# Token selection from logits of the turned residual, and attention scores in alternating row halves, in a hybrid encoder layer

## The diff under test

Three things change. The router no longer works on `h2`: TensorE turns the residual itself (`x1T`), half of it before the last part of the output projection, and multiplies it with router weights that carry the norm's gain and scale; the row's norm factor and a bias made from the shift come in when the logits are formed. The selection counts, for each of four values, how many beat it, in one go for groups and experts; `ids` is built from places within an expert for up to four tiles of each expert (64 columns, not 24), and the counts of tiles, the table of tiles and the places of the results (`pos`) follow it, after the first gathered tile. `h2` is made by GpSimd, ScalarE and, for the last tile, VectorE; GpSimd's parts of the first tile's gate weights go to VectorE, VectorE's part of the up weights to GpSimd; later tiles look their column of `ids` up in the table. The score products of attention alternate between the two kv heads, which lie in partitions 0 to 63 and 64 to 127, and write to two banks in turn.

```diff
             load_in(0, 0, 0)
             load_in(0, 0, 1)
             load_in(1, 1, 0)
+            load_down(0, 0)
+            sp.wait_ge(h2_pool, TT - 1)
+            sp.wait_ge(h2_dve, 1)
             load_in(1, 1, 1)
-            load_down(0, 0)
 
             def tile_loads(s, q, e, before):
                 sp.wait_ge(chunk_used, gate_done(s - 2))
@@ -696,9 +729,9 @@
                     sp.wait_ge(chunk_used, down_done(s - 3))
                 load_down(before, 1 - q)
 
+            for s in (2, 3):
+                tile_loads(s, s % 2, s, s - 1)
             last_pair = load_last_pair(sp)
-            for s in (2, 3):
-                tile_loads(s, s % 2, expert(s), expert(s - 1))
             with sp.Fori(2, last_pair + 1) as i:
                 for q in range(2):
                     s = i * 2 + q
...
-                for n in range(A_HEADS // 2):
-                    name = f"score{b}.{n}"
-                    wait_bank(pe, name)
-                    for h in (2 * n, 2 * n + 1):
-                        at, j = h // PAIRS * A_HD, h % PAIRS
-                        mm = pe.matmul(bank(name)[:, (h % 2) * SEQ:(h % 2 + 1) * SEQ],
-                                       rot[at:at + A_HD, 1 + j, b * P:(b + 1) * P],
-                                       rot[at:at + A_HD, 0, r * SEQ:(r + 1) * SEQ],
-                                       start=True, stop=True)
-                    mm.then_inc(psum_full, 1)
+                for n in range(2):
+                    names = [f"score{b}.{n}", f"score{b}.{n + 2}"]
+                    for name in names:
+                        wait_bank(pe, name)
+                    for i in range(2):
+                        for kv, name in enumerate(names):
+                            j = 2 * n + i
+                            mm = pe.matmul(bank(name)[:, i * SEQ:(i + 1) * SEQ],
+                                           rot[kv * A_HD:(kv + 1) * A_HD, 1 + j, b * P:(b + 1) * P],
+                                           rot[kv * A_HD:(kv + 1) * A_HD, 0, r * SEQ:(r + 1) * SEQ],
+                                           start=True, stop=True)
+                            if i == 1:
+                                mm.then_inc(psum_full, 1)
 
             def mlstm_scores(u):
...
             wait_emptied(pe, "mT3")
             for j in range(4):
                 widen(("upm", j), m_parts)
-            for h in range(2):
-                for j in range(4):
-                    if h == 0:
...
-            for t in range(TT + 1):
-                if t < TT:
-                    pe.wait_ge(h2_ready, t + 1)
-                    for h in range(2):
-                        transposes(f"h2T{t}.{h}", [h2[:, t, (4 * h + n) * P:(4 * h + n + 1) * P]
-                                                   for n in range(4)])
-                if t >= 1:
-                    name = f"logit{t - 1}"
-                    wait_bank(pe, name)
-                    wait_emptied(pe, f"h2T{t - 1}.1")
-                    product(name, bank(name, 20), lambda k: h2T[:, (t - 1) % 2, k, :],
-                            lambda k: router_w[:, k, :], KD)
-
+            def router_shift():
+                wait_bank(pe, "shiftw")
+                pe.wait_ge(router_landed, 16 * 2)
+                product("shiftw", bank("shiftw", 20)[0:REQS, :], lambda k: modT[:, 6 + k // 4, k % 4, :],
+                        lambda k: router_w[:, k, :], KD)
+
...
+            def turn_x1(t, h):
+                wait_emptied(pe, f"wo{t}.{h}")
+                transposes(f"x1T{t}.{h}", [xbuf[:, t, (4 * h + n) * P:(4 * h + n + 1) * P] for n in range(4)])
+
+            def route_half(r, h):
+
+                for g in range(4):
+                    mm = pe.matmul(bank(f"router{r}")[g * QUAD:(g + 1) * QUAD, 0:SEQ], scaled_w[:, r, 4 * h + g, :],
+                                   x1T[:, 4 * h + g, r * SEQ:(r + 1) * SEQ], start=(h == 0), stop=(h == 1))
+                return mm
+
+            def sum_logits(r):
+                name = f"logits{r}"
+                wait_bank(pe, name)
+                wait_emptied(pe, f"router{r}")
+                for t in range(TPR):
+                    mm = pe.matmul(bank(name)[:, t * 20:(t + 1) * 20],
+                                   router_parts[:, r * SEQ + t * P:r * SEQ + (t + 1) * P], lc["pick"],
+                                   start=True, stop=True)
+                mm.then_inc(psum_full, 1)
+
+            router_shift()
+            for j in range(4):
+                pe.wait_ge(merged_ready, 2 * j + 2)
+                tokens_out(("wo0", j), [f"wo{t}.0" for t in range(TT)], merged)
+                if j == 0:
+                    spread_shift()
+            for j in range(4):
+                if j == 3:
+                    for t in range(TT):
+                        turn_x1(t, 0)
+                tokens_out(("wo1", j), [f"wo{t}.1" for t in range(TT)], merged)
+
+            turn_x1(0, 1)
+            turn_x1(1, 1)
+            pe.wait_ge(weights_scaled, 1)
+            wait_emptied(pe, "x1T3.0")
+            for r in range(REQS):
+                wait_bank(pe, f"router{r}")
+                route_half(r, 0)
+            turn_x1(2, 1)
+            turn_x1(3, 1)
+            wait_emptied(pe, "x1T1.1")
+            route_half(0, 1).then_inc(psum_full, 1)
+            wait_emptied(pe, "x1T3.1")
+            route_half(1, 1).then_inc(psum_full, 1)
+            pe.wait_ge(late_landed, 16)
+            for r in range(REQS):
+                sum_logits(r)
 
...
-            pe.matmul(bank(name, 80), lc["ones"], chosen_before, start=True, stop=False)
-            mm = pe.matmul(bank(name, 64), lc["tri"], route[:, 128:192], start=False, stop=True)
+            pe.matmul(bank(name, 64), lc["trim"], chosen, start=True, stop=False)
+            mm = pe.matmul(bank(name, 64), lc["ones"], chosen_upto, start=False, stop=True)
             mm.then_inc(psum_full, 1)
 
             name = "ids"
             wait_bank(pe, name)
+            pe.wait_ge(hot_tiles_ready, 1)
             for n in range(2 * TT):
-                pe.wait_ge(hot_slots_ready, 2 * n + 2)
-                mm = pe.matmul(bank(name, 2 * MAX_PAIRS), hot_place[n], hot_tile[n], start=(n == 0),
+                pe.wait_ge(hot_places_ready, n + 1)
+                mm = pe.matmul(bank(name, IDS_W), hot_place[n], hot_tile[:, n, :], start=(n == 0),
                                stop=(n == 2 * TT - 1))
             mm.then_inc(psum_full, 1)
...
             turn_x(0, 0, 1)
             pe.wait_ge(xT_dve, 1)
-            pe.wait_ge(pool_low, 1)
+            pe.wait_ge(dve_low, 1)
             expand_chunk(0, 0, 0, 0, 0)
             pe.wait_ge(xT_dve, 2)
+            pe.wait_ge(dve_low, 2)
+            expand_chunk(0, 0, 0, 1, 1)
+            pe.wait_ge(pool_low, 1)
+            expand_chunk(0, 0, 1, 0, 2)
             pe.wait_ge(pool_low, 2)
-            expand_chunk(0, 0, 0, 1, 1)
-            pe.wait_ge(dve_low, 1)
...
@@ -1332,29 +1416,41 @@
                     if (h, j) < (1, 2):
                         next_high((f"wo{h}", j))
 
+            def empty_x1(t, h):
+                wait_full(act, f"x1T{t}.{h}")
+                act.activation(x1T[:, 4 * h:4 * h + 4, t * P:(t + 1) * P],
+                               bank(f"x1T{t}.{h}").rearrange("p (k t) -> p k t", t=P), ACT.Copy).then_inc(act_emptied, 1)
+
+            def square_x1(t):
+                wait_emptied(act, f"wo{t}.1")
+                ins = act.activation(sqjunk1, xbuf[:, t, :], ACT.Square, accum_out=small[:, 40 + t:41 + t])
+                link(ins)
+
             for t in range(TT):
-                wait_emptied(act, f"wo{t}.1")
-                link(act.activation(sqjunk, xbuf[:, t, :], ACT.Square, accum_out=small[:, 40 + t:41 + t]))
-                act.activation(small[:, 44 + t:45 + t], small[:, 40 + t:41 + t], ACT.Sqrt, scale=1.0 / D,
-                               bias=eps[:, 0:1]).then_inc(x1_root, 1)
-            for t in range(TT):
-                for h in range(2):
-                    wait_full(act, f"h2T{t}.{h}")
-                    if t >= 2:
-                        wait_full(act, f"logit{t - 2}")
-                    act.activation(h2T[:, t % 2, 4 * h:4 * h + 4, :],
-                                   bank(f"h2T{t}.{h}").rearrange("p (k t) -> p k t", t=P),
-                                   ACT.Copy).then_inc(act_emptied, 1)
+                empty_x1(t, 0)
+            square_x1(0)
...
+            empty_x1(0, 1)
+            empty_x1(1, 1)
+            for t in range(1, TT):
+                square_x1(t)
+            act.activation(small[:, 44:48], small[:, 40:44], ACT.Sqrt, scale=1.0 / D, bias=eps[:, 0:1]
+                           ).then_inc(x1_root, 1)
+            act.wait_ge(rstd_ready, 1)
+            for t in range(TT - 1):
+                act.wait_ge(u_ready, TT + t + 1)
+                act.activation(u_rows[:, t, :], u_rows[:, t, :], ACT.Copy, scale=rstd[:, t:t + 1]).then_inc(v_ready, 1)
+
```

(212 more changed lines are left out.)

301 lines of the change are left out of this document (153 added, 148 removed).

## What the kernel has to compute

```python
def encoder_layer(x, c, ada_w, ada_b, norm1_g, w_in, conv_w, ...):
    mod = jax.nn.silu(c) @ ada_w + ada_b
    sh1, sc1, g1, sh2, sc2, g2 = jnp.split(mod[:, None, :], 6, axis=-1)
    h = rms_norm(x, norm1_g) * (1 + sc1) + sh1
    proj = h @ w_in
    ...
    attn = windowed_gqa(q, k, v, attn_sink)            # 8 heads of 64, 2 kv heads
    ...
    hm = (h_fw + h_bw).transpose(0, 2, 1, 3)           # bidirectional mLSTM, 4 heads of 128
    ...
    merged = bg[..., :D_MODEL] * (attn @ w_up_attn) + bg[..., D_MODEL:] * (mlstm_out @ w_up_mlstm)
    x = x + g1 * (merged @ w_out)
    h2 = rms_norm(x, norm2_g) * (1 + sc2) + sh2
    x = x + g2 * hier_moe(h2, rg_w, rg_b, re_w, re_b, w_gate, w_up, w_down)

def hier_moe(h, rg_w, rg_b, re_w, re_b, w_gate, w_up, w_down):   # 16 experts, D 1024, D_EXPERT 512
    g_logits = (t @ rg_w).astype(F32) + rg_b.astype(F32)
    g_prob = jax.nn.softmax(g_logits, axis=-1)
    grp = jnp.argmax(g_logits, axis=-1)
    p_grp = jnp.take_along_axis(g_prob, grp[:, None], axis=-1)
    e_logits = ((t @ re_w).astype(F32) + re_b.astype(F32)).reshape(-1, N_GROUPS, EXPERTS_PER_GROUP)
    e_in_grp = jnp.take_along_axis(e_logits, grp[:, None, None], axis=1)[:, 0]
    top_v, top_i = lax.top_k(e_in_grp, TOP_K)
    top_w = jax.nn.softmax(top_v, axis=-1) * p_grp
    ...
    for e in range(N_EXPERTS):
        he = jax.nn.silu(t @ w_gate[e]) * (t @ w_up[e])
        out = out + dense_w[:, e:e + 1] * (he @ w_down[e])
```

## Where the time went without the edit

| what | value |
|---|---|
| median of three runs | 852.57 us (851.3 to 854.39) |
| profiled execution, its own time | 853.12 us |
| profiled execution, span | 851.3 us |
| PE busy | 741.4 us, 87% of the span |
| DVE busy | 513.2 us, 60% |
| POOL busy | 415.7 us, 49% |
| ACT busy | 384.9 us, 45% |
| DMA, mean over the span | 231 GB/s |
| chain that ended last | PE 45%, POOL 19%, issue 11%, DVE 9%, POOLq 8%, DMA 4% |

### Its profile

How to read it: one execution, slowest core, us unless ns; L and a number is a source line. 1 busy time by engine, 2 the same in 40 slices (tenths; PEclk the granted TensorE clock), 3 DMA queues, 4 the chain that set the end, 5 groups by cost and what they waited for, 6 DMA issues and landing times.

```text
span 851.3 us, 10032 instructions
## 1 busy us (share of the span) xinstructions
PE 741.4 (87%) x3748; PEld 595.2 (70%) x3748; DVE 513.2 (60%) x641; ACT 384.9 (45%) x454; POOL 415.7 (49%) x167
## 2 busy tenths in 40 slices
PE   2889999989999999979997339999999999999920
PEld 1666777767888888868886337777778777787720
DVE  0435544350654456794237555888888878888827
ACT  3322222313425324423214226677767677777513
POOL 0422332333423223356731432878877887887740
PEclk9899999989999999999996559999999999999975
DMA  8949565447332232272318617999999999996353
GB/s 329 306 119 366 158 199 175 153 169 222 90 88 75 62 87 75 80 281 99 99 50 333 284 49 300 365 377 393 405 391 376 396 383 374 397 389 263 123 198 147
DMA packets 78026, 196.31 MB, mean 231 GB/s; under 512 B 13366, under 2 KB 46302, under 8 KB 71336
## 3 DMA queue, kind: packets, MB, share of 16 engines
q1 hardware_dynamic: 66368, 160.51, 52.1%
q0 software_dynamic: 5680, 21.81, 7.2%
q10 hardware_dynamic: 5944, 13.52, 4.3%
HBM read 179.00 MB, written 16.83 MB: 230 GB/s over the span
## 4 chain that ended last, share of the span: by engine, by line
PE 45%; POOL 19%; issue 11%; DVE 9%; POOLq 8%; DMA 4%; ACT 1%; SPq 1%; DVEq 0%; ACTq 0%
PE psum L723 31%; POOL up_low L2119 11%; POOLq L2138 8%; POOL down_low L2119 5%; PE psum L799 3%; DMA slots<-ada_w 2%; PE psum L781 2%; POOL inout L2114 2%; PE psum L948 2%; PE psum L715 2%; PE psum L893 1%; DMA front_ring<-w_in 1%; PE psum L928 1%; PE psum L809 1%; PE psum L907 1%
## 5 line engine op out<-in xcount | busy, mean ns | idle before, releaser
L2060 POOL TENSOR_TENSOR low_ring<-front_ring,high_ring 128x1024 fp32r<-128x1024 f32 x52 | 127.6, 2455 | 258.9 <-ACT high_ring L1176 258.9
L1176 ACT ACTIVATE high_ring<-front_ring 128x1024 fp32r<-128x1024 f32 x52 | 55.0, 1058 | 206.5 <-PE psum L723 143.1
L723 PE MATMUL psum<-chunk_high,xsT_low 128*128 128x512 f32 x264 | 107.3, 407 | 9.7 <-POOL up_low L2119 5.3
L1350 ACT ACTIVATE chunk_high<-front_ring 128x2048 fp32r<-128x2048 f32 x48 | 91.7, 1915 | 47.9 <-DVE inout L1968 24.3
L723 PE MATMUL psum<-h_low,high_ring 128*128 128x512 f32 x296 | 111.9, 396 | 0.0
L723 PE MATMUL psum<-chunk_high,xsT_high 128*128 128x512 f32 x264 | 104.0, 394 | 0.0
L2119 POOL TENSOR_TENSOR down_low<-front_ring,chunk_high 128x2048 fp32r<-128x2048 f32 x16 | 90.7, 5668 | 15.5 <-ACT chunk_high L1350 15.5
L723 PE MATMUL psum<-h_high,low_ring 128*128 128x512 f32 x232 | 94.9, 409 | 3.1 <-DVE h_low L1542 2.7
L723 PE MATMUL psum<-h_high,high_ring 128*128 128x512 f32 x232 | 91.2, 393 | 0.0
L1956 DVE TENSOR_TENSOR down_low<-front_ring,chunk_high 128x2048 fp32r<-128x2048 f32 x16 | 58.3, 3646 | 29.0 <-ACT chunk_high L1350 29.0
L1350 ACT ACTIVATE chunk_high<-slots 128x2048 fp32r<-128x2048 f32 x32 | 61.1, 1913 | 27.9 <-PE psum L1014 14.6
(11 more groups left out here) (294 smaller groups left out, 1557.3 us busy)
## 6 DMA issues: line engine op xcount, KB each, us to landing
front_ring<-w_down SPq DMA_DIRECT2D x16, 2048.0 KB, 11.5
front_ring<-w_in SPq DMA_DIRECT2D x34, 512.0 KB, 5.7
xbuf<-ada_w SPq DMA_DIRECT2D x32, 512.0 KB, 4.7
slot<-w_gate SPq DMA_DIRECT2D x8, 2048.0 KB, 11.4
slots<-w_up SPq DMA_DIRECT2D x8, 2048.0 KB, 10.5
slots<-w_gate SPq DMA_DIRECT2D x8, 2048.0 KB, 11.3
front_ring<-w_up SPq DMA_DIRECT2D x8, 2048.0 KB
y_rows<-inout ACTq DMA_DIRECT2D x16, 512.0 KB, 10.9
```

The lines of the kernel that those rows point to most:

```text
L723: mm = pe.matmul(out, lhs(a, k), rhs(b, k), start=(start and k == 0 and a == 1), stop=(stop and k == count - 1 and (a, b) == (0, 0)))
L1176: act.activation(dst, src.rearrange("p (k n) -> p k n", k=KD), ACT.Copy).then_inc(high_ready, 1)
L1350: act.activation(chunk_high[place], raw_chunk(q, which, j), ACT.Copy).then_inc(chunk_split, 1)
L2060: pool.tensor_tensor(low, src, high.bitcast(F32), ALU.subtract).then_inc(low_ready, 1)
```

## Measured

Run time went down by 1.3%.

The changed kernel took 842.21 us (median of four, 840.58 to 843.68) beside 853.21 us for the kernel before: a ratio of 0.987, 95% interval 0.984 to 0.990. It is faster, by 11 us where 21.6 us were forecast. Timed once more later, beside other runs of the kernel before (median 856.25), it took 840.46 us, a ratio of 0.982 (0.979 to 0.985): 15.8 us less.

What follows compares the result with a forecast made beforehand. The prediction took the route from the output projection to the first gathered tile as alone setting the end: 852.6 - 20 (earlier gather) - 3 (scores) + 1 (table read) = 830.6 us, predicted as 831 us, range 819 to 843.

Steps and rivals of the forecast that it cites:

- an earlier first gather: At the first expert tile: the gather starts near 480 us instead of 500.3, a gain of 20 us.
- the scores: In attention: 2.96 us per token tile, half gone if products on opposite row halves overlap, 4 to 6 us; 3 counted.
- a table that GpSimd now reads: Before each later gather: the column read is mostly hidden in GpSimd's 1.59 us idle time; 1 us added.
- The route from the output projection to the first expert tile: From VectorE's last additions to the first gather: it alone sets the end; logits near 464 us, `ids` near 476 us.
- the landing of the last store of `h2`: Before the first gather: 8 us instead of the earlier 16.5 us, with three of five weight blocks landed by then.
- the last row block of `h2`: Before the first gather: `h2` rows are made on ScalarE and GpSimd until about 472 us, then stored to HBM.
- the selection: From logits to `ids`: about 15 dependent VectorE operations and two matmul rounds, near 12 us instead of 23.5.
- Turns and small products in TensorE's stream: Ahead of VectorE's last additions: turns of half the residual and the shift's small products make them 5 to 6 us later.
- The expert stage: Behind the first gather: it passes on the 20 us gain of the earlier gather.
- The strongest way to the other side: Table read costs GpSimd 3.5 us in each of 14 tiles, `h2` stores land at 500 us: 877 us; chance of slower 0.06.

## Looking back

### Why the prediction had the direction right and the gain too large

**What the change was worth.** The kernel was forecast to go from 852.6 to 831 us. It took 842.2 us beside 853.2, and 840.5 us beside 856.3 when timed again. That it is faster holds in both; the gain was 11.0 and 15.8 us, not 21.6. Three terms carried the forecast: 20 us for an earlier first gather, 3 us for the scores, and 1 us back for a table that GpSimd now reads.

**The route from the output projection to the first expert tile: right mechanism, the store mis-sized.** The forecast let the gather start 29 us after VectorE's last additions, with `ids` and the rows of `h2` in HBM nearly together. It started 38.7 us after them (445.9 to 484.5 us in the profile), where it was 54.6 us before. The step that failed is the landing of the last store of `h2`, taken as 8 us because three of five weight blocks would be in by then. That was nearly so (two were in, and the third landed 0.7 us after the store's issue), yet the store took 15.05 us. This is the main cause of the small gain. Two blocks of 2 MB were still to come, one of them issued 0.5 us ahead of the store by the change itself, and this block landed at 482.7 us, 1.3 us before the store. While the store was under way the DMA engines moved 379 GB/s, about 5.7 MB, which I estimate to be those two blocks and the stores. With three of the five weight blocks held back, the last three stores landed in 3.0 us each; when the blocks were released ahead of the gather, the gather took 12.3 us instead of 4.3 and nothing was won. With the blocks held until the gather had landed, and VectorE's counts moved out of the way of the first tile, the gather started 29.7 us after the last additions, and the kernel took 835.15 us, beside 840.46 for the changed kernel on the same chip. So of the missing gain 5.3 us came back. Its ratio to the kernel before, 0.975 (0.972 to 0.978), is the one that the forecast had (831 over 852.6), but for a kernel with two further changes: that is luck. The forecast had the price of a store from a median of four in the profile before, 16.5 us, off the path there. The stores there took 10.4 to 20.2 us, the last one 20.2. The forecast then discounted the median without a row that showed a store landing sooner. "DMA: Bandwidth & Descriptors" of the Trainium skill, section "Issuing engines are not separate DMA queues", says that transfers started by different engines run on the same 16 DMA engines and interleave. The traces agree: across SyncE's weight loads GpSimd's stores took 11.1 to 15.2 us and a gather 12.3 us, and clear of them 3.0 and 4.3 us.

**Two further microseconds on that route: GpSimd's new work.** The forecast had the last row block of `h2` ready about 21 us after the last additions; its store was issued after 23.1 us, 2.05 us after GpSimd had nothing else to do. VectorE makes that block behind part of the selection, and its operations on two SBUF operands stood still while GpSimd added the shift to the rows: 1.84 us for 128x80 elements, ending with GpSimd's operation, and 2.53 us for 128x320, where a row of the same shape just before took 0.49 us. The forecast counted about 15 operations and 12 us for the selection and missed whom they would run beside: it took 18.0 us, from 456.4 to 474.4 us. By the rows about 6 us of this are such standing (an estimate from rows of the same or a similar shape). Most of it was hidden by the late store. No run took GpSimd's additions away, so this cause is read from the rows and not tried. The change also removed such a wait: before it, the selection's second operation took 4.42 us for 128x16 elements, from 476.04 to 480.46 us, beside two weight parts on GpSimd that ended at 480.43 us.

**The stream ahead of it: adds and gains both a little larger.** Turns and small products in TensorE's stream were put at 5 to 6 us. With the old score order kept, the stretch from the first scores to the last additions grew by 7.4 us. The work was sized well, at 5.0 us; the other 2.4 us are a wait that the forecast left out, ahead of the first small product, for VectorE to finish the merge. The scores were put at 3 us for the chance that row halves don't overlap. They do: 0.96 us for each token tile, 3.7 us in all, and the kernel before with only the new score order had a ratio of 0.993 (0.991 to 0.995). It is a third of the scores' time, not half. "TensorEngine Tiling (Array Packing)" of the Trainium skill, section "Key Properties", says that different tiles can execute weight loads and matmuls in parallel; the traces agree, as far as 2.00 us against 2.96 goes.

**The expert stage: not passed on in full.** The forecast let the stage pass the earlier start on, less 1 us for reading a table before each gather. The read is free: with it taken out the stage took 349.6 us, with it 349.8. But the stage is 3.3 us longer than before the change (346.5 us). Tile 4 came 22.2 us after tile 3, since TensorE waited 3.08 us for its rows: the two gathers behind the first pair had become code of their own ahead of GpSimd's loop, and the loop's first gather, which starts 1.93 us after the row ahead of it and not 0.84 us, now served a tile whose rows were due. It also took 2.28 us and not 0.98 us, beside a VectorE part that ran from 547.05 to 549.33 us. With the old loop put back (and no table read) its first gather had the same 1.94 us ahead of it, but served tile 2; the step from tile 3 to tile 4 was 19.6 us and the stage 347.7 us. Why a first pass is slower was not tried, and 1.2 us of the stage stay unexplained.

**The sum.** In the profiles the last additions start 0.2 us later (7.4 us added, 3.7 us of scores gained, and 3.4 to 4 us from a faster stretch ahead of the scores that the change does not touch), the route is 16.1 us shorter and the expert stage 3.3 us longer: 12.5 us of span. Without the chance lead the change is worth about 9 us by these profiles; the two timings, 11 and 15.8 us, lie above that, and what makes up the difference is not settled. Against the forecast, by the same profiles: the store took 7 us more and was issued 2 us later, the stream added 2 us more, the expert stage lost 3.3 us where 1 us was counted, and the scores gave 0.7 us more.

**The strongest way to the other side** was stores that land only at 500 us and a table read that outlasts GpSimd's idle time, with 877 us. The first was the right danger, but the store landed at 484.0 us. The second did not occur: the read was put at 3.5 us, which no run shows; its rows on GpSimd's sequencer run from 539.02 to 539.67 us in the loop's first pass, 0.65 us, while GpSimd was still busy with a weight part until 543.79 us.

### What to carry to other kernels

When a change takes compute off a path, look for the transfers that will be last there, and price each by a row that shows it under the traffic it will then meet: here a 512 KB store took 3 us alone and 15 us across the last two blocks, 4 MB, of prefetched weights, one of them issued at the same moment. Hold back prefetches that nobody needs yet until the small transfer on the path has landed, the one after it included, and check that the engines' orders let the earlier start through. Count what the held blocks cost later: here one step of the expert stage grew from 15.3 to 17.6 us. Before moving small VectorE operations beside long GpSimd ones, look for short rows that end exactly when a GpSimd row ends.

### What the runs showed of the hardware

- A VectorE operation with two SBUF inputs can stand for all of a running GpSimd operation, and of the next one: a scan of 128x16 elements took 9.35 us from 483.04 us, with GpSimd's two operations running from 483.37 to 492.33 us. The scan's row starts 0.33 us before the first of them and stood all the same. A subtraction of 128x512 elements with one PSUM input ran unhindered beside the same GpSimd work (two took 1.29 us from 486.31 us, in the run with the counts moved). "SBUF — State Buffer" of the Trainium skill, section "SBUF: two separate sides", calls the port pair that both engines share an exclusive lock, held for the whole instruction; VectorE operations with two SBUF inputs take part in it when GpSimd's operation reads SBUF. The trace agrees.
- It also goes the other way: GpSimd's part of a gather took 0.95 to 1.03 us in most places, and 1.84 to 2.84 us where a VectorE part with two SBUF inputs was already running (501.65 us before the change, 525.03 and 547.90 us in the changed kernel, 477.75 and 480.15 us with the counts moved). In the changed kernel's gather at 587.28 us such a part started 0.24 us behind it, and the gather took 0.98 us.
- TensorE's products over 64 partitions, in turn on partitions 0 to 63 and 64 to 127 and into two banks, took 2.00 us for 16 records, and 2.96 us in the old order, though each record still lasts 376 ns.
- In the stretch from 165 to 190 us the granted clock was 0.86 before the change and 1.00 in the first profile of the changed kernel; in the others it was 0.86 or 0.93. In the middle of it TensorE stands idle for 2.6 to 3.1 us, waiting for moves of ScalarE. Behind this the granted clock was 0.50 (1.2 GHz, the lower of the two levels) from 179 to 183 us before the change, and 1.00 in the first profile after it; the idle time was 2.95 and 2.80 us. The 24 products right behind it took 8.47 us before the change and 5.68 us in the first profile after it, so single profiles of this kernel can differ by nearly 3 us for that reason alone. The length of the idle time doesn't tell the two apart: with only the score order changed it was 2.64 us, and the clock fell.
